# Hybrid encoder step: four gate products moved to the streams' attention, the prompt's attention reordered

### Which function is being tuned?

```
h = rmsnorm(x);  z = h @ W_in      # split: diff q | k | v | MLA q-down | MLA kv-down | gate_a | gate_b
oa = rmsnorm(diff_attention(...)) @ W_a_br      # per head: softmax(map 0) - lam * softmax(map 1)
ob = mla_attention(...) @ W_b_br
m = sigmoid(gate_a) * oa + sigmoid(gate_b) * ob
x = x + m @ W_out
x = x + conv_ffn(rmsnorm(x))
```

### What was edited?

Per layer, four of the eight gate b blocks (the odd ones) leave the prompt's differential attention. They get numbers between the v projection and the rest (`B_EARLY`) and are made in the streams' differential attention: each over two rounds, four parts of 2 k steps (`early_part`), one part after `new_keys` and one after `new_turn`. ACT writes their tanh to `turn` (free there), SP stores it to `late_dram` and loads it into `mixed_b` once the head's scores no longer need that memory. `outputs_turn` moves to another PSUM bank.

In the prompt's stage the remaining blocks are three per eight steps: a gate (8 k steps, over steps 0 to 3), a `W_b_br` block (4, steps 4 and 5), a `W_b_br` block (4, steps 6 and 7). The loop of three passes is written out: 32 steps with constant indices, so the staging copies of POOL go and PE reads `qT`, `kT` directly. `ds_` gets three buffers in their room. PE's order becomes scores(g+2), turn(g), both block parts, values(g); DVE's maxima run two steps ahead instead of one, ACT's exps stay one ahead. `mla_prompt` and `diff_prompt` are put into a loop of one pass with its own register; nothing else of `mla_prompt` changes. The count of blocks, products and splits is the same.

```diff
+EARLY = KD // 2
+B_EARLY = B_V + KD
+B_MIX = B_EARLY + EARLY
-        ds_, d_eT, d_qs, d_bias, d_ks = run(
-            ZW, ("d_s", [P, 2, 2, PM]), ("d_eT", [P, 2, QT + 1, P]), ("d_qs", [P, 2, SEQ]),
-            ("d_bias", [P, 2, PM]), ("d_ks", [P, 2, PM]))
+        ds_, d_eT, d_bias, o_stage = run(
+            ZW, ("d_s", [P, 3, 2, PM]), ("d_eT", [P, 2, QT + 1, P]), ("d_bias", [P, 2, PM]), ("o_stage", [P, 2, SEQ]))
...
         def mix_units(u):
-            first, last = (0, KD) if u // 2 % 2 == 0 else (0, 4)
-            return [(last * (2 * (u % 2) + x) // 4, last * (2 * (u % 2) + x + 1) // 4) for x in range(2)]
+            return ((None, (0, 0, 1)), ((0, 1, 2), (0, 2, 3)), ((0, 3, 4), (0, 4, 5)), ((0, 5, 7), (0, 7, 8)),
+                    (None, (1, 0, 2)), ((1, 2, 3), (1, 3, 4)), (None, (2, 0, 2)), ((2, 2, 3), (2, 3, 4)))[u]
+        early_acc = acc[:, 1, :, 0:HALF]
```

On SP:

```diff
+                early_block(0)
+                early_block(1)
...
+                    if n == 2:
+                        early_block(3)
+                    if n % 2 == 0:
+                        early_store(n // 2 - 1)
+                    if n >= 4 and n % 2 == 0:
+                        b_block(0, n // 2 - 2)
...
+                for i in range(H // 2):
+                    if i + 1 < H // 2:
+                        b_block(i + 1, 0)
+                        b_block(i + 1, 1)
+                    early_gate(i)
+                    if i + 1 < H // 2:
+                        b_block(i + 1, 2)
```

On PE, the prompt's stage:

```diff
+                with e.Fori(0, 1) as own:
+                    l = layer + own
...
+                    for g in range(2):
+                        scores(g)
+                    for g in range(H * QT):
+                        if g + 2 < H * QT:
+                            scores(g + 2)
+                        turn(g)
+                        mix_part(g, 0)
+                        mix_part(g, 1)
+                        values(g)
```

On PE, the streams' stage:

```diff
+                def early_part(n, part):
+                    b = B_EARLY + n // 2
+                    slot = b % 2
+                    k0 = 4 * (n % 2) + 2 * part
+                    if k0 == 0:
+                        e.wait_ge(w_split[slot], uses(l, slot, b // 2 + 1))
+                        e.wait_ge(acc_free[1 - slot], uses(l, 1 - slot, (b - 1) // 2 + 1))
+                        e.sem_inc(past_wait, 1)
+                    for k in range(k0, k0 + 2):
+                        last = product(slot, k, KD, hn_hi, hn_lo, out=early_acc)
...
                     if n + 1 < STREAMS:
                         new_keys(n + 1)
+                    if n < STREAMS:
+                        early_part(n, 0)
...
                     if n >= 1:
                         new_turn(n - 1, True)
+                    if n < STREAMS:
+                        early_part(n, 1)
```

On ACT:

```diff
+                    exps(0)
+                    for g in range(H * QT):
+                        i2, u = divmod(g, 2 * QT)
+                        if g + 1 < H * QT:
+                            exps(g + 1)
+                        if u == 4:
+                            gate_b(i2)
+                        transposed(g)
+                        if g:
+                            outputs(g - 1)
+                        if u in (1, 5, 6):
+                            split(l, B_MIX + 3 * i2 + (1, 5, 6).index(u) + 1)
...
+                def early_gate_out(j):
+                    s = arrived(l, B_EARLY + j)
+                    e.wait_ge(late_stored, 16 * (l * (LATE + EARLY) + LATE + j))
+                    e.sem_inc(past_wait, 1)
+                    act(halves(turn), early_acc, ACT.Tanh, scale=0.5).then_inc(acc_free[s], 1)
```

On DVE, the prompt's stage (in the streams' stage DVE has one `split` more in every odd round):

```diff
+                    for g in range(H * QT):
+                        i2, u = divmod(g, 2 * QT)
+                        finish(g)
+                        if u == 0 and i2:
+                            gated_b(i2 - 1, 1)
+                        if u == 6:
+                            gated_b(i2, 0)
+                        if u in (2, 6, 7):
+                            split(l, B_MIX + 3 * i2 + (2, 6, 7).index(u) + 1)
                         e.drain()
+                        if g + 2 < H * QT:
+                            maxima(g + 2)
```

On POOL:

```diff
-                        copy(d_ks[:, hh], one(kT[:, ds(i2 * 2 + hh, 1), 0:NEW]))
-                        copy(d_qs[:, hh], one(qT[:, ds(i2 * 2 + hh, 1), META:NEW])).then_inc(a["qs"], 1)
+                    e.dma_start(d_bias[:, h % 2, :], toeplitz[h]).then_inc(bias_loaded[h % 2], 16)
```

More of the change, by code:

```diff
@@ new lines, in mla_prompt, with exps, transposed, late_gate_out @@
+            def mla_prompt(layer):
+                with e.Fori(0, 1) as own:
+                    l = layer + own
+                    a = att["mla"]
+                    def exps(g):
+                        n = META + P * (g % QT + 1)
+                        e.wait_ge(a["max"], l * H * QT + g + 1)
+                        e.sem_inc(past_wait, 1)
+                        c = g % 3
+                        act(ms[:, c, 0:n], ms[:, c, 0:n], ACT.Exp, bias=negmax[:, c:c + 1], accum_out=sums[:, c:c + 1]).then_inc(a["exp"], 1)
+                    def transposed(g):
+                        h, i = divmod(g, QT)
+                        e.wait_ge(a["turned"], l * H * QT + g + 1)
+                        e.sem_inc(past_wait, 1)
+                        last = act(mla_eM[h % 3][:, P * i:P * (i + 1)], tpt[0][0:META, 0, :], ACT.Copy)
+                        for k in range(0, i + 1, 2):
+                            over = min(k + 2, i + 1)
+                            last = act(mla_turned(h, i, k, over), tpt[0][:, 1 + k:1 + over, :], ACT.Copy)
+                        last.then_inc(a["pT"], 1)
+                    def late_gate_out(t):
+                        s = arrived(l, B_LATE + t)
+                        e.wait_ge(late_stored, 16 * (l * (LATE + EARLY) + t))
+                        e.sem_inc(past_wait, 1)
+                        act(halves(late_gate[:]), tq[:, :, 0:HALF], ACT.Tanh, scale=0.5).then_inc(acc_free[s], 1)
+                        e.drain().then_inc(late_ready, 1)
+                    for g in range(2):
+                        exps(g)
+                    for g in range(H * QT):
+                        i2, u = divmod(g, 2 * QT)
+                        transposed(g)
+                        if g + 2 < H * QT:
+                            exps(g + 2)
+                        if u == 0 and i2:
+                            late_gate_out(i2 - 1)
+                        if u == 2:
+                            split(l, B_LATE + i2 + 1)
+                    late_gate_out(LATE - 1)
@@ new lines, in mla_prompt, with maxima, finish, outputs @@
+            def mla_prompt(layer):
+                with e.Fori(0, 1) as own:
+                    l = layer + own
+                    a = att["mla"]
+                    def maxima(g):
+                        n = META + P * (g % QT + 1)
+                        e.wait_ge(a["scores"], l * H * QT + g + 1)
+                        e.wait_ge(a["turned"], l * H * QT + max(g - 2, 0))
+                        e.sem_inc(past_wait, 1)
+                        c = g % 3
+                        e.tensor_tensor_reduce(ms[:, c, 0:n], mla_scores(g)[:, 0:n], mla_mask[:, PM - n:PM], MLA_SCALE, -3.0e38, ALU.add, ALU.max, maxes[:, c:c + 1])
+                        e.drain()
+                        ts(negmax[:, c:c + 1], maxes[:, c:c + 1], -1.0, None, ALU.mult).then_inc(a["max"], 1)
+                    def finish(g):
+                        n = META + P * (g % QT + 1)
+                        c = g % 3
+                        e.wait_ge(a["exp"], l * H * QT + g + 1)
+                        e.sem_inc(past_wait, 1)
+                        e.reciprocal(recips[:, c:c + 1], sums[:, c:c + 1])
+                        e.drain()
+                        ts(ms[:, c, 0:n], ms[:, c, 0:n], recips[:, c:c + 1], None, ALU.mult).then_inc(a["p"], 1)
+                    def outputs(i2):
+                        e.wait_ge(a["out"], l * (H // 2) + i2 + 1)
+                        e.sem_inc(past_wait, 1)
+                        copy(obT[:, i2, :], ps[:, 3, 0:SEQ]).then_inc(a["out_done"], 1)
+                    for g in range(3):
+                        maxima(g)
+                    e.drain()
+                    finish(0)
+                    e.drain()
+                    for g in range(H * QT):
+                        i2, u = divmod(g, 2 * QT)
+                        if g + 1 < H * QT:
+                            finish(g + 1)
+                        if g + 3 < H * QT:
+                            maxima(g + 3)
+                        if i2 and u == 1:
+                            outputs(i2 - 1)
+                        if u == 2:
+                            split(l, B_LATE + i2 + 1)
+                        e.drain()
+                    outputs(H // 2 - 1)
@@ L2111, in _ @@
                     new_mixer(n)
+                    if n % 2:
+                        split(l, B_EARLY + n // 2 + 1)
```

595 lines of the change are left out of this document (251 added, 344 removed).

### Where does the old version spend its time?

One profiled execution on the slowest core, in us unless ns is written; L12 is line 12 of the kernel. 1 busy time (PEld: TensorE's weight loads), 2 busy tenths in 40 slices (PEclk: granted clock), 3 DMA queues, 4 the chain that ended last, 5 costly groups with the idle time before them and its releaser, 6 DMA issues.

```text
span 2874.7 us, 52115 instructions
## 1 busy us (share of the span) xinstructions
PE 2673.4 (93%) x17276; PEld 2484.3 (86%) x17276; DVE 1438.6 (50%) x2546; ACT 931.7 (32%) x2064; POOL 239.7 (8%) x636
## 2 busy tenths in 40 slices
PE   6899989899999999999888999998999999999997
PEld 5877879777799999999888778896778989999996
DVE  5645221344455763746647442214545557557375
ACT  3325223345511431312233442234554123222122
POOL 3100100200000110101001001002000001001010
PEclk8989989999999999999989899998999999999998
DMA  4231214511132222222223112234111222222222
GB/s 126 50 74 37 66 42 127 173 41 47 38 93 78 59 71 70 72 73 72 57 70 68 48 37 68 66 110 157 50 41 52 87 62 73 74 74 66 74 66 79
DMA packets 379406, 207.25 MB, mean 72 GB/s; under 512 B 66726, under 2 KB 369052, under 8 KB 379250
## 3 DMA queue, kind: packets, MB, share of 16 engines
q1 hardware_dynamic: 352130, 186.21, 23.1%
q10 hardware_dynamic: 22528, 10.75, 1.2%
q0 software_dynamic: 4592, 8.35, 1.0%
HBM read 186.87 MB, written 20.56 MB: 72 GB/s over the span
## 4 chain that ended last, share of the span: by engine, by line
PE 82%; DVE 5%; ACT 4%; issue 4%; DVEq 2%; DMA 1%; ACTq 0%; SPq 0%; POOLq 0%; POOL 0%
PE ps L622 22%; PE ps L626 21%; PE ps L623 21%; PE ps L783 1%; PE ps L812 1%; DVE w_lo L1734 1%; PE ps L706 1%; ACT w_hi L1277 1%; PE ps L677 1%; PE ps L680 1%; ACT d_s L1361 1%; PE ps L810 1%; PE ps L732 1%; PE ps L919 1%; PE ps L931 1%
## 5 line engine op out<-in xcount | busy, mean ns | idle before, releaser
L622 PE MATMUL ps<-hn_hi,w_hi 128*128 128x328 f32 x2848 | 905.0, 324 | 15.5 <-DVE w_lo L1734 10.2
L623 PE MATMUL ps<-hn_lo,w_hi 128*128 128x328 f32 x2848 | 882.6, 315 | 0.0
L626 PE MATMUL ps<-hn_hi,w_lo 128*128 128x328 f32 x2848 | 666.4, 316 | 0.0
L1734 DVE TENSOR_TENSOR w_lo<-w_raw,w_hi 128x1024 fp32r<-128x1024 f32 x300 | 367.0, 1224 | 507.3 <-ACT w_hi L1277 503.2
L1277 ACT ACTIVATE w_hi<-w_raw 128x1024 fp32r<-128x1024 f32 x300 | 316.6, 1057 | 863.5 <-PE ps L626 641.5
L622 PEld LDWEIGHTS ps<-hn_hi,w_hi 128*128 128x128 f32 x2848 | 543.1, 191 | 38.9 <-issue 35.0
L623 PEld LDWEIGHTS ps<-hn_lo,w_hi 128*128 128x128 f32 x2848 | 544.1, 191 | 0.2
L626 PEld LDWEIGHTS ps<-hn_hi,w_lo 128*128 128x128 f32 x2848 | 489.1, 190 | 0.0
L622 PE MATMUL ps<-s_hi,w_hi 128*128 128x328 f32 x704 | 221.4, 321 | 19.7 <-DVE w_lo L1734 14.4
L623 PE MATMUL ps<-s_lo,w_hi 128*128 128x328 f32 x704 | 220.8, 319 | 0.0
L626 PE MATMUL ps<-s_hi,w_lo 128*128 128x328 f32 x704 | 167.1, 320 | 0.0
(11 more groups left out here) (344 smaller groups left out, 3971.7 us busy)
## 6 DMA issues: line engine op xcount, KB each, us to landing
w_raw<-in_w_in SPq DMA_DIRECT2D x98, 512.0 KB
w_raw<-in_w_up SPq DMA_DIRECT2D x88, 512.0 KB
w_raw<-in_w_down SPq DMA_DIRECT2D x32, 512.0 KB
out<-tok_out ACTq DMA_DIRECT2D x32, 256.0 KB, 2.3
k_past<-in_cache_a_k SPq DMA_DIRECT2D x16, 512.0 KB, 5.2
v_past<-in_cache_a_v SPq DMA_DIRECT2D x16, 512.0 KB, 3.9
w_raw<-in_w_a_br SPq DMA_DIRECT2D x16, 512.0 KB
w_raw<-in_w_out SPq DMA_DIRECT2D x16, 512.0 KB
```

The costliest lines, as they stand in the source:

```text
L622: mm(dst[:, c, :], w_hi[:, slot, k, :], x_hi[:, k, cols], start=(k == 0), stop=False)
L623: mm(dst[:, c, :], w_hi[:, slot, k, :], x_lo[:, k, cols], start=False, stop=False)
L626: last = mm(dst[:, c, :], w_lo[:, slot, k, :], x_hi[:, k, cols], start=False, stop=(k == nk - 1))
L1734: tt(w_lo[:, slot], w_raw[:, slot], w_hi[:, slot].bitcast(F32), ALU.subtract).then_inc(w_split[slot], 1)
```

### What were the times without the change?

| | us |
|---|---|
| median of 3 runs (2871.71 to 2876.35) | 2873.76 |
| the profiled execution | 2876.27 |
| its span, first to last instruction | 2874.7 |
| PE busy in the span | 2673.4 |
| DVE, ACT, POOL busy | 1438.6, 931.7, 239.7 |
| mean granted TensorE clock | 0.951 |

### What happened to the run time?

New time over old: 0.9886, so faster.

| | before | after |
|---|---|---|
| median of 4 runs each, us | 2872.74 (2869.96 to 2876.35) | 2837.91 (2834.74 to 2840.43) |
| profiled execution, us | 2876.27 | 2840.43 |
| its span, us | 2874.7 | 2838.9 |

The ratio is 0.9886, with a 95% interval of 0.9871 to 0.9901: 34.8 us or 1.1% faster. The forecast was 2851 us (2828 to 2874).

What follows compares the result with a forecast made beforehand. PE, busy for 93% of the span, was taken as the bound. Per layer -35.8 + 24.3 = -11.5 us, twice -23.0: profiled 2876.3 becomes 2853.3, the median 2.5 lower, so 2851 us (range 2828 to 2874).

Steps and rivals of the forecast that it cites:

- The prompt's stage: Prompt's attention on PE: eight steps fall from 46.1 to 36.4 us; with edges the stage gains 35.8 us per layer.
- the wait in step 6: Prompt's stage: PE waits for DVE's split queued after gated_b; 0.5 us per eight steps, bounds 0 and 1.6.
- the attention itself: Prompt's stage: 10.85 us of four steps left after k steps and waits; 21.7 us kept in eight steps.
- The edges: Start of the prompt's stage: products begin later, partly at half clock; 3 us per layer, bounds 1 and 5.
- The streams' stage: Streams' attention on PE: four moved blocks add 28.3 us, less 4 filled; 24.3 us more per layer.
- the filling: Streams' first two rounds: moved products fill PE's idle time; 4 us per layer, bounds 0 and 7.1.
- the sign of being wrong: Streams' stage: the prediction would be wrong if the eight rounds grow by 28 us or more.
- The rest: Written-out loop and loops of one pass: no gain or loss, bounds 3 us in all.
- its own case: Whole kernel: prompt's gain outweighs streams' growth, -3 to -18.5 us per layer, 2837 to 2868 us; chance 0.72.
- One: Both stages: only the blocks move, waits return elsewhere and streams' rounds fill nothing; 2874 us, no change; chance 0.10.
- Two: Prompt's stage: DVE becomes the bound, eight steps take 43.0 us; the kernel slows to 2904 us; chance 0.10.
- Three: Streams' stage: rounds hide products in 21.1 us without weight loads, growing only 7.2 us; 2817 us; chance 0.08.

Runs made afterwards that it cites:

- e6: Changed kernel with the split of the second output block one step earlier (ACT in step 4, DVE in step 5): 2830.9 us, ratio 0.9865.
- e5: Changed kernel with both product parts of the streams' round 0 put ahead of its scores: 2835.4 us.
- e7: Changed kernel with half of the moved products left out, one k step per part instead of two (gates come out wrong): 2826.5 us, one run.
- e1: Changed kernel with all eight gate b blocks kept in the prompt's stage, none in the streams': 2828.5 us, ratio 0.9848.
- c1: Changed kernel with the edits of e5 and e6, plus four k steps of the first gate block among the prompt's first scores: 2827.5 us, ratio 0.9845.
- c2: e1 with four k steps of the first gate block among the prompt's first scores: 2826.8 us, ratio 0.9851.
- e9: Changed kernel with PE's order of before, two probability buffers and maxima one step ahead; blocks stay moved: 2929.8 us, ratio 1.0202.
- e4: Changed kernel with maxima one step ahead on DVE instead of two: 2932.5 us, one run.
- e2: Changed kernel with PE's order of before in a prompt step; three buffers and maxima two steps ahead stay: 2866.9 us, ratio 0.9988.

### Why the prediction came out as it did

*The prompt's stage.* The forecast was 36.4 us for eight steps; 35.51 were measured, 34.53 without the wait in step 6. The cause that I gave that wait (the split behind gated_b) is the one that e6 removes, and its size, forecast as 0.5, was 0.9 us. The step that was off is "What is left, 23.05 - 10.6 - 1.6 = 10.85 us, is the attention itself." By that, eight steps without waits take 35.9; they take 34.53, so the attention is 34.53 - 14.2 = 20.4 us and not 21.7. The rest was hidden in gaps that I had taken for usual: in the old order six of the eight scores in a pass stand behind turn with a gap of 0.17 us (the last row above), and in the new one they follow values without any (690.08). The gaps ahead of weight loads that the trace marks add up to 9.3 us in a pass before and 5.3 after. Their difference of 4 us nearly makes the difference of the passes, 46.27 - 35.51 - 7.1 for the eight k steps = 3.7.

*The edges.* I put 3 us on the later start of the products. They began 6.55 us after the first scores (607.03 to 613.58) where before it was 3.24, and the window from 607 stands at 0.50: right in cause and size. With it the stage gained 38.1 and 42.6 us where 35.8 were forecast. Both figures have low-clock steps of the first profile of before in them (9.02 us instead of 7.43 in layer 1, 9.79 and 6.27 instead of 7.26 and 5.72 in layer 2); against the second profile the gains are 36.9 and 41.2.

*The streams' stage.* Here a step failed: "I bound the filling by 0 and by 7.1 us [...] and take 4, more than half". The rounds grew by 28.25 us in layer 1 and 26.5 in layer 2, the latter against 32.2 us with a slow round in them; against the second profile of before it is 28.6 and 28.1. That is the full 28.3 us of the products, and the sign of being wrong that the prediction named. In sum nothing was filled, but round by round it is not so simple. Two round starts of before, with the 537.08 of the earlier trace rows:

```profile
541.50 0.76 PEld L1074 LDWEIGHTS ps<-keyT,q_bd 128*32 128x32 f32 x16 [1.59 <-issue]
...
545.96 0.14 PEld L1074 LDWEIGHTS ps<-keyT,q_bd 128*32 128x32 f32 x3
```

Rounds 0, 1 and 2 of layer 1 grew by 3.64, 2.03 and 3.01 us, where the products' own time is 3.54 in each: rounds 1 and 2 did hide 2.0 us. In round 0 PE took its work in the order written: the long idle time lies ahead of its scores, the parts stand behind them, and the first two k steps ran at half clock (1.59 and 1.62 us), so the 1.4 us or so that this round filled it lost again. e5 shows the room: put into the wait, the same four k steps cost 0.6 us. And the five late rounds grew by 3.77 to 3.98 us each, 1.9 more in all than the products' time, which took back what rounds 1 and 2 had given. A k step has its predicted price there (e7: 0.89 us), but a late round has some 0.4 us on top, with half the products too (in e7 the round of 3.50 before takes 5.64, 2 x 0.885 + 0.37 more). So the rounds took 7.4 to 7.7 us and not 7.2. The rows show 0.20 us of it, a new gap ahead of the values (at 587.97 in the changed kernel's trace); the rest is not explained. The store of a gate, which was costed at nothing, makes ACT wait 0.38 us in round 4, and up to 2.33 where the rounds are shorter (e7). Of round 0 the trace had said it all: the 3.93 us stood in the earlier trace rows at the round's start, and I did not ask on which side of it the products would be.

*The rest.* I took nothing, with bounds of 3 us, for the loops of one pass and all else. Outside the two stages 5 to 12 us less were spent, about 8 on average, in every kernel with the change or parts of it. This was not foreseen, and it is not explained: it is spread over several stretches that compute what they did before. Behind the second layer's stages, for one, 693.0 and 693.1 us pass in the two profiles of before and 688.0 to 690.0 in all twelve others. The prompt's MLA attention, which got a loop of one pass, takes 81.5 to 81.9 us before from its first scores to its last values and 80.9 to 82.0 in five of the kernels that have the loop, so it is not there. No kernel with the change but without the one-pass loops was run, so the cause stays open. Two readings of the prediction were also off without moving its point: of its two loop edges only 675.34 is one (698.39 lies in the middle of a pass of eight steps), and its lower bound for the prompt's stage, 31.4 us, leaves out the 5 us that it allows the edges; with them it is 29.4, and its own case ends at 2872 instead of 2868.

*The sum.* By medians -34.8, forecast -23. The stages gave -26.5 by the first profile of before and -21.6 by the second, close to the forecast: the prompt's better gain made up for the filling that was not there. By the first profile that is 3.5 of the 13 us; the other 9 are the open rest. So the number was right to 0.5%, partly by errors that cancel, and that is luck.

*The rivals.* One ("only the blocks move", waits come back): the move is indeed worth nothing (e1, c1 against c2), but the waits do go, by order and lead. I had not made a case in which the move itself is the useless part. The Trainium skill, in Perfetto Trace Analysis, Optimization Strategy, says that where the most-contended engine changes over time, interleaving such regimes may improve the time. Here it doesn't (2827.5 us with the move in c1, 2826.8 without it in c2): PE is the bound of a late streams' round before and after, and e7's 0.89 us shows a k step paid in full. In the old order the move even cost 59 us (e9): the streams' rounds grew by 54 to 56 us over both layers, and the prompt's stage, with eight k steps less in each pass, gave nothing back. Two (DVE the bound): DVE has no waits for exps in the stage's list, and a pass takes 35.5, not 43 us. Three (rounds hide 21 us): they hid 2 and lost them again; in the window from 546 to 556 PE is busy for all 10 us and loads for 8.93.

### What carries over to other kernels?

Before products are moved from one stage to another, separate in the profile what they cost from what they cover: where PE is busy from end to end they cost their full time in either place, and in a stage that waits they may be the cover. An order and a lead (how many steps ahead a neighbouring engine works) are one decision: here, with the blocks moved, the order alone gained nothing (e4 against e9), the lead alone most (e2), and only both together got below the kernel before by more than a few us. When work is placed into idle time, mark on which side of the wait it stands in program order; and try the cheapest cure for a wait (one queue entry a step earlier, e6) before anything larger.

### What did the runs show of the hardware?

In these runs a wait of PE inside a busy stage could cost more than its length. Behind 1.12 and 1.02 us (e2), 3.04 us (e9) or the 1.37 us ahead of scores in the old order (before, second profile), the granted clock averaged 0.67, 0.62 and 0.83 in the window that follows, between its two levels of 2.4 and 1.2 GHz. In e2 and in the kernel before the same step, with the same waits, took 9.0 us instead of 5.8 and 8.8 instead of 7.3. In e9 step 2 took 10.5 us in the regular passes and 6.2 in the first, at full clock; 2.06 of the difference are a wait that the first pass lacks, so 2.2 are the clock's. After waits of the same length it did not always fall: in e2 some passes kept full clock, and so did e7's layer 2 behind 1.68 us. The Trainium skill, in TensorE: Matmul & The Clock Gate, What's actually happening, says that the array's clock is halved by default and that activity releases it; the windows of the changed kernel agree, with 0.50 from 607 to 614, where PE is busy for 4.36 of 7 us, and 1.00 from 546 to 556, where it is busy throughout. For a sum on this kernel it means that a wait removed is worth its length and now and then some 1.3 to 3.2 us more (7.1 to 9.0 us instead of 5.8 in e2). This part comes and goes: the ten runs of e2 lie between 2858 and 2876 us, at mean granted clocks of 0.953 and 0.945.
